# Gated linear attention: scores and outputs computed with the small operand loaded, outputs normed per row and turned back

## The diff under test

Scores: `qx` (or `sel`) is loaded, 32 columns, and 128 keys of `kx` are streamed; the ten products of a chunk go to four groups of 32 partitions, in three slots of a bank. VectorE masks the scores in the bank and adds up the slots; a product with `fold` adds the groups and turns the result, and ScalarE copies it to `att`. Outputs: `qx` and `att` are loaded, 16 columns, and 128 values are streamed, the four heads into four groups of partitions. ScalarE copies the rows out, squares them with a sum per row, and scales them by the inverse root, in three parts; TensorE turns them back, two chunks a step, and VectorE multiplies them with the gate, which has the norm's weight in it. The mask has 384 columns instead of 160.

```diff
@@ -769,8 +769,14 @@
 STURN_AT = {SEXP_AT + 1 + i: i for i in range(NCC + 1)}
 SVALUE_AT = {SEXP_AT + 2 + NCC + i: i for i in range(NCC + 1)}
 FOX_LAST = NSLOT + TIMES_LAG + 1
-SPART = [(0, 192, tick_at(13) + 1), (192, OWN, None)]
 NSTEP = tick_at(NCHUNK) + 2
+OPART = [(0, 6), (6, 12), (12, NCHUNK)]
+ORING = 7
+ROOT_STEP = {tick_at(hi) + 2: i for i, (lo, hi) in enumerate(OPART[:-1])}
+SCALE_STEP = {x + 1: i for x, i in ROOT_STEP.items()}
+ROUND_STEP = {x + 2 + r: (i, r) for x, i in ROOT_STEP.items() for r in range(3)}
+LSLOT = (NLV + 2) // 2
+ACOL = LSLOT * P
 
...
 def attend(nc, d):
...
+        ones = sb("ones_l", [P, 1])
+        fold = sb("fold", [P, P // 2])
...
-        mask = sb("mask", [P, NLV + 1, 2, CQ])
+        mask = sb("mask", [P, LSLOT, CH])
...
-        qx = sb("qx", [P, GBUF, NQX, 2, 2, GRP // NCORES])
+        qx = sb("qx", [P, GBUF, NQX, 2, GCH, 2, CQ])
         eend = sb("eend", [P, GBUF, 2, GCH])
-        prod = sb("prod", [P, 2, NLV + 1, 2 * CQ])
+        arow = sb("arow", [P, CH])
         att = sb("att", [P, 2, GH, CQ])
...
-        oT = sb("oT", [P, GH, OWN])
+        orow = sb("orow", [P, ORING, GV])
+        oT = sb("oT", [P, GH, 6, CQ])
...
-        osq = ex[:].rearrange("p l g t -> p (l g t)")[:, 0:GH * 192].rearrange("p (h t) -> p h t", h=GH)
+        stats = sb("stats", [P, 3, NCHUNK])
+        ssq, orms, oinv = stats[:, 0], stats[:, 1], stats[:, 2]
...
+        def rounds(i):
+
+            lo, hi = OPART[i]
+            return [list(range(c, min(c + 2, hi))) for c in range(lo, hi, 2)]
+
+        def rounds_before(i):
+            return sum(len(rounds(j)) for j in range(i))
+
+        def place(c):
+            return c - next(lo for lo, hi in OPART if lo <= c < hi)
+
+        def turned_out(i, r):
+            last = i == len(OPART) - 1 and r == 1
+            return ps[:, B_SA if last else B_KV, 0 if last else 256:256 if last else 512].rearrange("p (c h x) -> p c h x", c=2, h=GH)
 
...
+            def store_out(i):
+                lo, hi = OPART[i]
+                sp.wait_ge(gated, hi)
+                target = d["mixT"][FOX:D].rearrange("(h p) t -> p h t", p=P)
+                if lo == 0:
+                    sp.dma_start(target[:, :, OP:OWN], oT[:, :, 0, 0:ON]).then_inc(g_stored, 16)
+                    lo = 1
+                sp.dma_start(target[:, :, CQ * (lo - 1):CQ * (hi - 1)], oT[:, :, place(lo):place(hi - 1) + 1]).then_inc(g_stored, 16)
 
             load_gates(0)
...
+            def take_att(c):
+                n = chunk(c)[2]
+                act.wait_ge(folded, c + 1)
+                if c >= 2:
+                    act.wait_ge(out_done, c - 1)
+                act.activation(att[0:n, c % 2], ps[0:n, B_L, ACOL:ACOL + GH * CQ].rearrange("p (h m) -> p h m", h=GH), ACT.Copy).then_inc(att_ready, 1)
+
             def take_out(c):
-                m = chunk(c)[3]
                 act.wait_ge(out_done, c + 1)
-                act.activation(oT[:, :, own_tokens(c)], ps[:, B_TO, 256:256 + GH * CQ].rearrange("p (h m) -> p h m", h=GH)[:, :, 0:m],
-                               ACT.Copy).then_inc(out_taken, 1)
-
-            def norm_out(i):
-                lo, hi, at = SPART[i]
-                act.wait_ge(k_exp, PARTS * NGROUP)
-                act.wait_ge(out_taken, 13 if i == 0 else NCHUNK)
-                if i:
-                    act.wait_ge(gated, GH)
-                act.activation(osq[:, :, 0:hi - lo], oT[:, :, lo:hi], ACT.Square, scale=GK ** -0.5).then_inc(squared, 1)
-                for h in range(GH):
-                    act.wait_ge(sq_summed, GH * i + h + 1)
-                    act.wait_ge(squared, i + 1)
-                    act.activation(osq[:, h, 0:hi - lo], ps[:, B_L if i and h % 2 else B_SA, 0:hi - lo], ACT.Sqrt,
-                                   scale=1.0 / GV, bias=eps[:]).then_inc(rooted, 1)
+                if c >= ORING:
+                    i = next(i for i, (lo, hi) in enumerate(OPART) if lo <= c - ORING < hi)
+                    act.wait_ge(back_turned, rounds_before(i) + (c - ORING - OPART[i][0]) // 2 + 1)
+                out = ps[:, B_TO, 2 * P + P * (c % 2):3 * P + P * (c % 2)]
+                act.activation(orow[:, c % ORING], out, ACT.Copy).then_inc(out_taken, 1)
+                act.activation(out, out, ACT.Square, scale=GK ** -0.5, accum_out=ssq[:, c:c + 1]).then_inc(squared, 1)
+
+            def root(i):
+                lo, hi = OPART[i]
+                act.wait_ge(squared, hi)
+                act.activation(orms[:, lo:hi], ssq[:, lo:hi], ACT.Sqrt, scale=1.0 / GV, bias=eps[:]).then_inc(rooted, 1)
+
+            def scale(i):
+                act.wait_ge(n_inverted, i + 1)
+                for c in range(*OPART[i]):
+                    act.wait_ge(out_taken, c + 1)
+                    act.activation(orow[:, c % ORING], orow[:, c % ORING], ACT.Copy, scale=oinv[:, c:c + 1]).then_inc(scaled, 1)
 
             act.wait_ge(r_in, 32)
...
                         take_out(t - 1)
+                    if t < NCHUNK:
+                        take_att(t)
...
+                if step in ROOT_STEP:
+                    root(ROOT_STEP[step])
+                if step in SCALE_STEP:
+                    scale(SCALE_STEP[step])
+            root(len(OPART) - 1)
+            scale(len(OPART) - 1)
 
         @block.vector
...
                 for e in range(2):
                     half = slice(e * GK, (e + 1) * GK)
-                    last = dve.tensor_tensor(qx[half, kbuf, :, :, e, 0:m], q[half, :, q0:q0 + m].unsqueeze(1).to_broadcast([GK, NQX, 2, m]),
-                                             eq[half, :, :, 0:m], ALU.mult)
+                    for cc in range(m // w):
+                        own = slice(cc * w, (cc + 1) * w)
+                        last = dve.tensor_tensor(qx[half, kbuf, :, :, cc, e, 0:w],
+                                                 q[half, :, q0 + cc * w:q0 + (cc + 1) * w].unsqueeze(1).to_broadcast([GK, NQX, 2, w]),
+                                                 eq[half, :, :, own], ALU.mult)
                 last.then_inc(q_ready, 1)
...
             def weigh(c):
 
                 n = chunk(c)[2]
                 dve.wait_ge(l_done, c + 1)
+                x = ps[:, B_L, 0:ACOL].rearrange("p (l s) -> p l s", l=LSLOT)[:, :, 0:n]
+                dve.tensor_tensor(x, x, mask[:, :, 0:n], ALU.mult).then_inc(l_masked, 1)
+                dve.wait_ge(l_masked, c + 1)
                 if c:
-                    dve.wait_ge(att_ready, c)
-                x = ps[0:n, B_L, 0:2 * (NLV + 1) * 2 * CQ].rearrange("p (k x) -> p k x", k=2)
-                dve.tensor_tensor(prod[0:n].rearrange("p k l x -> p k (l x)"), x,
-                                  mask[0:n].rearrange("p l e m -> p (l e m)").unsqueeze(1).to_broadcast([n, 2, (NLV + 1) * 2 * CQ]),
-                                  ALU.mult).then_inc(l_masked, 1)
-                dve.wait_ge(l_masked, c + 1)
-                if c >= 2:
-                    dve.wait_ge(out_done, c - 1)
-                dve.tensor_reduce(att[0:n, c % 2].rearrange("p (k e) m -> p k (e m)", k=2), prod[0:n].rearrange("p k l x -> p k x l"),
-                                  AX.X, ALU.add).then_inc(att_ready, 1)
+                    dve.wait_ge(folded, c)
+                dve.tensor_reduce(arow[:, 0:n], x.rearrange("p l s -> p s l"), AX.X, ALU.add).then_inc(arow_ready, 1)
...
-            def norm_out(i):
-                lo, hi, at = SPART[i]
-                for h in range(GH):
-                    dve.wait_ge(rooted, GH * i + h + 1)
-                    dve.reciprocal(osq[:, h, 0:hi - lo], osq[:, h, 0:hi - lo]).then_inc(n_inverted, 1)
-                    dve.wait_ge(n_inverted, GH * i + h + 1)
-                    dve.scalar_tensor_tensor(out=oT[:, h, lo:hi], in0=oT[:, h, lo:hi], scalar=gn[:, h:h + 1], in1=osq[:, h, 0:hi - lo],
-                                             op0=ALU.mult, op1=ALU.mult).then_inc(scaled, 1)
-                    dve.wait_ge(scaled, GH * i + h + 1)
-                    dve.tensor_tensor(oT[:, h, lo:hi], oT[:, h, lo:hi], gr[:, h, lo:hi], ALU.mult).then_inc(gated, 1)
+            def invert_out(i):
+                lo, hi = OPART[i]
+                dve.wait_ge(rooted, i + 1)
+                dve.reciprocal(oinv[:, lo:hi], orms[:, lo:hi]).then_inc(n_inverted, 1)
+
+            def gate_out(i, r):
+                chunks = rounds(i)[r]
+                dve.wait_ge(back_turned, rounds_before(i) + r + 1)
+                if i and r == 0:
+                    dve.wait_ge(g_stored, 16 * (i + 1))
+                for c in chunks:
+                    m = chunk(c)[3]
+                    own = slice(CQ * (c - 1), CQ * c) if c else slice(OP, OWN)
+                    dve.tensor_tensor(oT[:, :, place(c), 0:m], turned_out(i, r)[:, c - chunks[0], :, 0:m], gr[:, :, own], ALU.mult).then_inc(gated, 1)
 
             dve.memset(qb[HD:HD + 2].bitcast(F32), 1.0).then_inc(ones_set, 1)
+            dve.memset(ps[:, B_L, :], 0.0).then_inc(ones_set, 1)
```

(143 more changed lines are left out.)

## The program it belongs to

```python
def _gla_chunk(S, inp):
    q, k, v, g = inp
    L = q.shape[1]
    qf = q.astype(jnp.float32) * (GLA_DK ** -0.5)
    kf = k.astype(jnp.float32)
    vf = v.astype(jnp.float32)
    b = jnp.cumsum(g, axis=1)
    o_inter = jnp.einsum('blhk,bhkv->blhv', qf * jnp.exp(b), S)
    tri = jnp.tril(jnp.ones((L, L), bool))[None, :, :, None, None]
    diff = b[:, :, None] - b[:, None, :]
    decay = jnp.exp(jnp.where(tri, diff, -jnp.inf))
    A = jnp.einsum('bthk,bshk,btshk->bhts', qf, kf, decay)
    o_intra = jnp.einsum('bhts,bshv->bthv', A, vf)
    b_last = b[:, -1]
    k_dec = kf * jnp.exp(b_last[:, None] - b)
    S_new = jnp.exp(b_last)[..., None] * S + jnp.einsum('blhk,blhv->bhkv', k_dec, vf)
    return S_new, o_inter + o_intra

def _merge(fox_o, gla_o, gr, gla_norm_g, w_out):
    B, T = fox_o.shape[:2]
    gn = gla_o * lax.rsqrt(jnp.mean(jnp.square(gla_o), axis=-1, keepdims=True) + EPS)
    gated = gn.reshape(B, T, GLA_VW) * gla_norm_g.astype(jnp.float32) * jax.nn.silu(gr.astype(jnp.float32))
    mix = jnp.concatenate([fox_o, gated.astype(fox_o.dtype)], axis=-1)
    return mix @ w_out
```

## The kernel as it stood

| | us |
|---|---|
| median of 3 runs | 1126.41 |
| profiled execution, its own time | 1125.54 |
| span of its slowest core | 1124.0 |
| TensorE busy in the span | 936.1 (83%) |
| VectorE busy | 498.2 (44%) |
| ScalarE busy | 355.0 (32%) |
| GpSimd busy | 244.0 (22%) |

### One profiled run, no edit

One profiled execution on the slowest core, in us unless ns is written; L12 is line 12 of the kernel. 1 busy time (PEld: TensorE's weight loads), 2 busy tenths in 40 slices (PEclk: granted clock), 3 DMA queues, 4 the chain that ended last, 5 costly groups with the idle time before them and its releaser, 6 DMA issues. The chain is left out here.

```text
span 1124.0 us, 16095 instructions; the slowest of 8 cores (1106.4 to 1124.0 us)
## 1 busy us (share of the span) xinstructions
PE 936.1 (83%) x5528; PEld 774.4 (69%) x5528; DVE 498.2 (44%) x798; ACT 355.0 (32%) x580; POOL 244.0 (22%) x117
## 2 busy tenths in 40 slices
PE   0699998999999999704589788988893879999995
PEld 0697686677678678701257576766673869999995
DVE  2831563542640371025665435344412457777422
ACT  2522221401421431120333434233311544444431
POOL 2440021200110120133222122222000414444440
PEclk9999999999999999955686689676665889999998
DMA  9113314213213524198963545620004626556611
GB/s 291 59 31 95 118 58 150 66 68 140 85 68 104 178 76 142 46 224 194 254 176 111 122 102 143 215 48 20 20 1 133 252 83 195 174 183 225 210 54 39
DMA packets 60975, 139.18 MB, mean 124 GB/s; under 512 B 10304, under 2 KB 29520, under 8 KB 55984
## 3 DMA queue, kind: packets, MB, share of 16 engines
q1 hardware_dynamic: 58432, 127.48, 38.0%
q10 hardware_dynamic: 2464, 10.66, 3.0%
HBM read 108.77 MB, written 29.35 MB: 123 GB/s over the span
## 5 line engine op out<-in xcount | busy, mean ns | idle before, releaser
L1860 PE MATMUL ps_ffn<-h,wsp_n 128*128 128x260 f32 x1056 | 130.3, 286 | 4.7 <-DVE h L1807 4.6
L1860 PEld LDWEIGHTS ps_ffn<-h,wsp_n 128*128 128x128 f32 x1056 | 129.6, 190 | 5.9 <-issue 5.8
L697 PE MATMUL ps_project<-h_high,w_high 128*128 128x512 f32 (+2 forms) x320 | 118.7, 371 | 2.0 <-POOL h_low L385 2.0
L1686 POOL TENSOR_TENSOR wsp_n<-wraw_n,wsp_n 128x1024 fp32r<-128x1024 f32 (+1 forms) x34 | 88.0, 2587 | 144.2 <-ACT wsp_n L1728 144.2
L697 PE MATMUL ps_project<-h_high,w_low 128*128 128x512 f32 (+2 forms) x320 | 117.2, 366 | 0.0
L697 PE MATMUL ps_project<-h_low,w_high 128*128 128x512 f32 (+2 forms) x320 | 116.8, 365 | 0.0
L1035 POOL TENSOR_TENSOR kx<-kx,kr 128x1024 f32<-128x1024 f32 (+1 forms) x27 | 61.5, 2283 | 223.9 <-ACT kx L1088 223.9
L697 PE MATMUL ps_project<-w_high,h_high 128*128 128x512 f32 (+1 forms) x272 | 107.1, 394 | 0.0
L385 POOL TENSOR_TENSOR h_low<-x_raw,h_high 128x2048 fp32r<-128x2048 f32 (+2 forms) x10 | 42.5, 4249 | 295.6 <-ACT h_high L425 295.6
L697 PE MATMUL ps_project<-w_low,h_high 128*128 128x512 f32 (+1 forms) x272 | 106.0, 390 | 0.0
L697 PE MATMUL ps_project<-w_high,h_low 128*128 128x512 f32 (+1 forms) x272 | 106.0, 390 | 0.0
(11 more groups left out here) (196 smaller groups left out, 1537.7 us busy)
## 6 DMA issues: line engine op xcount, KB each, us to landing
w_raw<-in_w_in SPq DMA_DIRECT2D x24, 512.0 KB, 12.5
wraw_n<-in_w_gate SPq DMA_DIRECT2D x22, 512.0 KB, 3.5
wraw_n<-in_w_up SPq DMA_DIRECT2D x22, 512.0 KB, 5.0
wraw_n<-in_w_down SPq DMA_DIRECT2D x16, 704.0 KB, 4.7
x_raw<-in_x_all ACTq DMA_DIRECT2D x8, 1024.0 KB, 8.9
cache<-in_cache_k SPq DMA_DIRECT2D x8, 1024.0 KB, 13.5
cache<-in_cache_v SPq DMA_DIRECT2D x8, 1024.0 KB, 6.9
out_new_kT<-stage SPq DMA_DIRECT2D x16, 256.0 KB, 3.3
```

What stands on the lines that cost most here:

```text
L697: last = pe.matmul(out, lhs, rhs, start=k == 0 and m == 0, stop=k == KD - 1 and m == 2)
L1686: return e.tensor_tensor(wsp[:, t % SPLIT, LO, 0:k], wraw[:, t % RAW, 0:k], wsp[:, t % SPLIT, HI, 0:k].bitcast(F32), ALU.subtract)
L1860: last = pe.matmul(bank(t), wsp[:, t % SPLIT, w, k], rhs, start=i == 0 and k == 0 and m == 0, stop=(kind != "down" or i == 1) and k == dep ...
```

## Measured

New time over old: 0.9391, so faster.

The changed kernel takes 1057.05 us (median of 4 runs, 1055.69 to 1057.99) against 1125.24 us of the kernel before (median of 4): the ratio is 0.9391, with a 95% interval of 0.9351 to 0.9431. The profiled execution took 1055.69 us, with a span of 1054.1 us on its slowest core, core 4.

A forecast was written before the change was run, and what follows sets the result against it. TensorE was taken to set the attention stage's pace: some 77 us less of its busy time, of which 45 us in all, 3 from the tail, would shorten the kernel to 1080 us, 8 times in 10 between 1048 and 1108.

The forecast's parts named there:

- The stage is bound by TensorE, so work taken from it counts.: Attention stage: TensorE busy 259.7 of 300 us, so most of its time removed there should shorten the span.
- Some 77 us of TensorE busy time go, from the busy times of the groups.: Attention scores and outputs: about 112 us replaced by about 26, plus 14 for folding and turning back; net some 77 less.
- The diagonal's scores: Attention scores against sel, a fifth of the products: estimated to add a quarter of 43.8 us, 11 us.
- Of 77 us only 42 would show in the span, beside 3 from the tail; waits take the rest.: Attention stage: TensorE's waits for other engines grow when it arrives sooner; 45 us gained in all, 3 from the tail.
- The clock as the way to a slower kernel: gaps would hold it at 0.5.: Attention stage: added gaps hold the clock at 0.5, kernel ends near 1140 us; held unlikely, slower overall given 0.06.
- 43 ns a record for the new form, by the cached attention's rows.: New scores and outputs: 340 + 272 records at the cached attention's 43 ns each, about 26 us.
- 3 us from the tail.: Stage's end, where roots, reciprocals and gating run one after the other from 851.8 to 858.5 us: 3 us saved.

## Review

### Why the kernel became faster, and where the prediction went astray

**The main cause, in two parts.** The change made the kernel 68 us faster (1125.24 to 1057.05 us; 69 against the 1126.1 us that the kernel before took beside the experiments), nearly all of it inside the attention stage, whose pace TensorE sets. First, the new form of the products does the same with less work, where work is busy time times granted clock: 162.4 instead of 193.0 us of TensorE at the full clock. Second, the products that went away had held the clock down: the stage's granted clock rose from 0.72 to 0.85, and its other products became faster with it. A run that gave the changed kernel back nearly as much TensorE work as the kernel before has, in redundant products of the new form (191.3 us in all), took 1085.93 us at a clock of 0.87. So 40 us of the 69 came with TensorE's work about unchanged, and the other 29 us went with 29 us of work. How much of the 40 is the clock's alone depends on the count: the changed products lost 38.7 us of work and the redundant ones gave back 28.1, so some 30 us is an estimate of the clock's least part and 40 of its largest.

**That it is the kind of product that moves the clock** was shown by a second run with redundant products: nearly the same work (194.1 us), but with 128 columns loaded for 32 streamed, as the old scores had it. The clock fell to 0.79 and the time was 1104.19 us, 18 us more, of which some 7 us are its slightly larger filler. TensorE's busy share doesn't explain the clock: the engine was busy for 87% of the stage before (268.1 of 309.5 us) at 0.72, and for 78% after at 0.85. The Trainium skill, "TensorE: Matmul & The Clock Gate", Part 1, says that the clock gate follows how busy the engine has recently been; the busy time of the records is no measure of that here, for the two go opposite ways.

**Where the time is now bound.** TensorE still leads, with 54.1 us of waits in the stage instead of 41.4. Nearly all of the growth is its wait for ScalarE to copy turned rows of exp out of their one bank (3.5 to 14.7 us); waits for VectorE's copy of the forgetting attention's output (`ot`) stayed the same (15.9 and 15.7 us). The waits follow the clock more than the work: over the six kernels measured they were 41.4, 44.8, 47.8, 50.2, 54.1 and 54.5 us at clocks of 0.72, 0.78, 0.79, 0.80, 0.85 and 0.87. ScalarE also has 11.7 us more to do after the change; the share of that in the longer wait was not separated.

The steps of the prediction:

1. *The stage is bound by TensorE, so work taken from it counts.* Right. Either half of the change alone gained: the scores alone 30 us (ratio 0.9749), the outputs alone, with their norm by rows, 43 us (0.9601).
2. *Some 77 us of TensorE busy time go, from the busy times of the groups.* The engine's busy time did fall by 80.6 us, but the agreement is luck: one term was too large and another was missing. The groups that go were put at some 117 us, by adding up their busy times, although neighbouring records overlap: the eight products of a chunk's outputs have durations that sum to 2.9 us, and passed in 1.85. Counted from start to start those groups took 90.5 us of the stage, 66.7 us at the full clock. (The diagonal's scores were guessed at 11 us, where their row has 15.6.) The new form was put at 40 us and measured 28.0 us at the full clock, 39 us at 0.72: right. That leaves 38.7 us of work at the full clock, and the products that the change did not touch took 8 us back, so that 31 us went, 42.5 us at the clock of 0.72. The other 38.1 us of busy time (162.4 / 0.72 = 225.6 us against 187.5) are the clock's.
3. *Of 77 us only 42 would show in the span, beside 3 from the tail; waits take the rest.* This is the step that failed, and it is why 1080 us was forecast and 1057.05 came: the stage gave 67.9 us and not 42. Waits were allowed some 35 us of growth and grew by 12.7: 42.5 us of work and 38.1 us of clock, less 12.7, are the 67.9. Nor did waits swallow anything of the 29 us of dense work that was added: 54.5 us of waits with it and 54.1 without.
4. *The clock as the way to a slower kernel: gaps would hold it at 0.5.* The gaps did grow, but the clock rose to 0.85. The prediction had the right reason for doubt, that the work that goes is the one with the longest loads for the fewest columns, yet it put the clock into its sum at an unchanged 0.72 and so left out 38 us of busy time.
5. *43 ns a record for the new form, by the cached attention's rows.* By its own group rows it was 59 ns (34.4 us for 584 records), since each short burst drags a tail behind it that its group counts as busy. From start to start and at the full clock it was 37 ns (21.7 us for 592 records), against 30 ns for the cached attention's: at the full clock the sixteen records of a chunk's first four levels start within 0.46 us (773.97 to 774.43), 29 ns each, but the diagonal's four take 0.32 us, 80 ns each. That the diagonal fills only two of the four groups of columns may be the reason; it was not tested. Folding and turning back cost less than was said, so that the sum came out right. The Trainium skill, "TensorEngine Tiling (Array Packing)", Performance Considerations, recommends this exchange of operands with column tiling when few columns are streamed; the trace agrees, with 0.63 us for the outputs of a chunk in place of 1.85.
6. *3 us from the tail.* The norm's end did become 3.4 us shorter (9.0 to 5.6 us), but 2.5 us of it were lost again in the handover to the next stage, so that 1 us is left.

So the mechanism was right (TensorE sets the pace, and its work went down), and the size was not: of two terms missed, the growth of the waits was put too high and the rise of the clock was left out.

What stays open is which property of the old products counts for the clock, the long load or the short stream: the two were not separated. That the scores alone took only 12 us of work out is accounted for: their own products and the fold lost 17.4 us, and the products left as they were read 4.9 us more at the higher clock.

### What to carry to other kernels

Where a product loads 128 columns and streams 16 or 32, load the small operand instead and lay four such products side by side: here this took 39 us of those products' work at the full clock out (66.7 to 28.0 us), and let the clock rise as well. Price a change of TensorE in work at the full clock, busy time times granted clock over short windows, and keep the clock as a term of its own: some 30 to 40 of the 69 us here were the clock's. Work at the full clock is not quite a constant either: the untouched products of this stage read 126.0 us at a clock of 0.72 and 133.9 at 0.85. Busy times of groups that alternate on one engine can't be added up; take the pace from the timeline, first start to last end.

### What the hardware showed that was not expected

The clock answered to the kind of product and not to the share of busy records: with nearly the same work (191 to 194 us at the full clock) the stage had 0.72, 0.79 and 0.87, the more of the old form it held the lower. The busy share alone, 87% before and 78% after, would have pointed the other way. The waits of TensorE in this stage hardly answered to its load either: 54.1 us with 162.4 us of work, 54.5 us with 191.3. They were longest where the clock was highest, 41.4 us at 0.72 and 47.8 us at 0.79 with 193 and 194 us of work.
